# Half products for two more pairs of query tiles in each of two attention patterns, with the mask making moved

**Profile.** How to read it: one execution, slowest core, us unless ns; L and a number is a source line. 1 busy time by engine, 2 the same in 40 slices (tenths; PEclk the granted TensorE clock), 3 DMA queues, 4 the chain that set the end, 5 groups by cost and what they waited for, 6 DMA issues and landing times.

```text
span 1601.4 us, 24025 instructions
## 1 busy us (share of the span) xinstructions
PE 1519.1 (95%) x9279; PEld 860.4 (54%) x9279; DVE 617.9 (39%) x1433; ACT 444.2 (28%) x1246; POOL 132.6 (8%) x286
## 2 busy tenths in 40 slices
PE   9999989999999898899999999999999999898897
PEld 6877777643333333334987877866643333233332
DVE  4679993322222132124633544544421322122123
ACT  3488872211111121112144142231311111111112
POOL 1222231100000000001001202230000000000000
PEclk9999999999999999999999999999999999999999
DMA  9668877799999999999544957697899999999996
GB/s 343 216 199 265 257 215 320 254 424 414 426 425 426 428 425 428 427 424 400 196 147 155 330 198 237 185 279 290 338 423 381 428 425 425 428 426 425 429 424 261
DMA packets 112621, 542.37 MB, mean 339 GB/s; under 512 B 9452, under 2 KB 34228, under 8 KB 80242
## 3 DMA queue, kind: packets, MB, share of 16 engines
q1 hardware_dynamic: 95414, 485.20, 75.3%
q0 software_dynamic: 16800, 55.53, 11.2%
q10 hardware_dynamic: 316, 0.37, 0.1%
HBM read 524.81 MB, written 16.45 MB: 338 GB/s over the span
## 4 chain that ended last, share of the span: by engine, by line
PE 63%; DMA 21%; DVE 9%; ACT 4%; issue 2%; SPq 1%; POOL 0%; DVEq 0%; ACTq 0%
PE bank L1145 19%; DMA ring<-in_moe_w_gate_up 15%; PE bank L1550 10%; PE bank L1167 10%; DMA arena<-in_moe_w_gate_up 4%; PE bank L1479 3%; PE bank L957 3%; PE bank L1452 3%; PE bank L1570 3%; PE bank L1130 2%; PE bank L1845 2%; PE bank L1156 2%; DVE arena L2747 1%; ACT arena L2223 1%; PE bank L1182 1%
## 5 line engine op out<-in xcount | busy, mean ns | idle before, releaser
L1145 PE MATMUL bank<-ring,arena 128*64 128x512 f32 x1536 | 349.0, 608 | 34.2 <-DMA ring<-in_moe_w_gate_up 34.2
L1145 PEld LDWEIGHTS bank<-ring,arena 128*64 128x64 f32 x1536 | 115.2, 140 | 263.3 <-issue 257.1
L1550 PE MATMUL bank<-hT,ring 128*128 128x264 f32 x928 | 222.0, 392 | 0.0
L2582 DVE TENSOR_TENSOR arena<-arena,bank 128x512 f32<-128x512 f32 x32 | 34.4, 1074 | 427.7 <-ACT arena L1973 427.7
L1550 PEld LDWEIGHTS bank<-hT,ring 128*128 128x128 f32 x928 | 172.1, 191 | 31.2 <-issue 3.2
L1167 PE MATMUL bank<-ring,arena 128*32 128x512 f32 x1536 | 169.8, 593 | 3.6 <-ACT arena L1976 2.0
L1973 ACT ACTIVATE arena<-bank 128x512 f32<-128x512 f32 x32 | 19.1, 597 | 439.9 <-PE bank L1145 439.9
L1145 PE MATMUL bank<-arena 128*64 128x512 f32 x512 | 113.4, 593 | 10.7 <-DMA arena<-in_moe_w_gate_up 10.7
L2523 DVE SCALAR_TENSOR_TENSOR arena<-arena 128x1024 f32<-128x1024 f32 x30 | 38.5, 1284 | 179.3 <-ACT arena L1984 179.3
L1167 PEld LDWEIGHTS bank<-ring,arena 128*32 128x32 f32 x1536 | 50.3, 110 | 105.9 <-issue 101.1
L2513 DVE TENSOR_TENSOR X<-X,bank 128x512 f32<-128x512 f32 x128 | 80.5, 681 | 42.9 <-PE bank L1156 42.9
(11 more groups left out here) (389 smaller groups left out, 1744.7 us busy)
## 6 DMA issues: line engine op xcount, KB each, us to landing
ring<-in_moe_w_gate_up SPq DMA_DIRECT2D x56, 2048.0 KB, 25.4
ring<-in_moe_w_down SPq DMA_DIRECT2D x44, 2048.0 KB, 25.9
ring<-in_moe_w_gate_up SPq DMA_DIRECT2D x76, 1024.0 KB, 19.4
arena<-in_moe_w_gate_up SPq DMA_DIRECT2D x28, 2048.0 KB, 26.3
ring<-in_attn_qkv SPq DMA_DIRECT2D x18, 2048.0 KB, 11.6
arena<-in_moe_w_down SPq DMA_DIRECT2D x28, 1024.0 KB, 25.8
ring<-in_ssm_in_proj SPq DMA_DIRECT2D x10, 2048.0 KB, 13.3
arena<-in_cache_kv_w POOLq DMA_DIRECT2D x20, 512.0 KB, 7.9
```

What stands on the lines that cost most here:

```text
L1145: mm = pe.matmul(bank[j][e * SLOTS:(e + 1) * SLOTS, :], Xg[:, 4 * half + k, 2 * (p % 2) + e, :], weights(2 * half + e, p)[:, k, j * DE:(j ...
L1550: mm = pe.matmul(bank[i % 2][:, 0:T], wv[:, k, (i % 4) * P:(i % 4 + 1) * P], hT[:, k, :], start=(n == 0), stop=(n == DT - 1))
```

**Timings so far.**

| what | before |
|---|---|
| time, median of 3 (lowest to highest) | 1603.29 us (1602.67 to 1606.75) |
| the profiled execution: its time, its span | 1603.47 us, 1601.4 us |
| busy: TensorE, VectorE, ScalarE, GpSimd | 95%, 39%, 28%, 8% |
| the seven pairs: first and last product begin | 762.3 us, 812.2 us |
| first scores masked by VectorE: second, third pattern | 927.72 us, 1035.52 us |

**Computes.**

```python
qkv = (h @ w_qkv).reshape(nb, L, N_ATTN_GROUPS, 3, ATTN_HEADS, ATTN_HEAD_DIM)
for g, (window, dil) in enumerate(ATTN_PATTERNS):   # (128, 1), (512, 4), (2048, 16)
    q, k, v = qkv[:, :, g, 0], qkv[:, :, g, 1], qkv[:, :, g, 2]
    o, lam = band_attention(to_strided(q, dil), to_strided(k, dil), to_strided(v, dil), window // dil)
    outs.append(from_strided(o, dil))
    lams.append(from_strided(lam, dil))
y = combine_groups(outs, lams).reshape(nb, L, ATTN_WIDTH)
return y.astype(h.dtype) @ w_out, rows
```

**Change tried.** Query tiles 4 to 7 of the second and of the third pattern are made as two pairs with half products. For them VectorE makes weight sums and adds, and one job on cached keys is done ahead of the weight sums of a pattern, and one behind the adds of each pair. The sums of tokens move from an area that the second pattern needs to the residual's rows, the partial products have one buffer instead of two, and the weight sums of the later pairs lie in score buffers. In the first pattern the masks of the second and third pattern, which VectorE made ahead of the second pair's weight sums, are made behind the adds of the first two pairs. A pair of the later patterns is written in the lane order that its pattern wants.

```diff
-PAIRED = tuple(range(2, 2 * DT, 2))
+PAIRED = tuple(24 * g + i for g in range(3) for i in range(4 if g else 2, DT if g else 2 * DT, 2))
...
-        x_sums = yT.rearrange("p k t -> p (k t)").rearrange("p (s k t) -> p s k t", s=4, k=DT // 2)
-        spare_rows = rows_in.rearrange("p s d -> p (s d)")
-        w_sums = spare_rows[:, 0:3 * D].rearrange("p (b s k n) -> p b s k n", b=2, s=3, k=DT // 2)
-        partial = spare_rows[:, 3 * D:3 * D + 6 * HT_].rearrange("p (b s t) -> p b s t", b=2, s=3)
+        masks = [m(3 * P), m(P), m(P)]
+        x_sum4 = m(DT // 2, T // 2)
+
+        idle_rows = X.rearrange("p t d -> p (t d)")
+        x_sums = [idle_rows[:, s * DT // 2 * HT_:(s + 1) * DT // 2 * HT_].rearrange("p (k t) -> p k t", k=DT // 2)
+                  for s in range(3)] + [x_sum4]
+        partial = idle_rows[:, 3 * DT // 2 * HT_:(3 * DT // 2 + 3) * HT_].rearrange("p (s t) -> p s t", s=3)
+        w_room = [[rows_in.rearrange("p s d -> p (s d)")[:, b * 12 * P:(b + 1) * 12 * P] for b in range(2)],
+                  [sm.rearrange("p a b c -> p (a b c)"), pT.rearrange("p a b c d -> p (a b c d)")]]
...
-            q, r = bank[(i // 2 + 1) % 2], bank[i // 2 % 2]
+            first = (i // 2 + (i < 24)) % 2
+            q, r = bank[first], bank[1 - first]
             return q[:, 0:HT_], r[:, 0:HT_], r[:, 2 * P:2 * P + HT_]
 
+        def w_sum(i, s):
+
+            room = w_room[i >= 24][PAIRED.index(i) % 2].rearrange("p (s k n) -> p s k n", s=3, k=DT // 2)
+            return room[:, s]
+
         def projected(i, r):
 
-            return (qT if i < DT else kT)[:, i % DT, r * HT_:(r + 1) * HT_]
+            row = (qT if i % 24 < DT else kT)[:, i % DT, :]
+            if i < 24:
+                return [(row[:, r * HT_:(r + 1) * HT_], lambda x: x)]
+            j0, j1 = (0, HT_ // LANES) if r == 0 else (HT_ // LANES, LQ)
+            lanes = (row[:, 0:TP].rearrange("p (l j) -> p l j", l=LANES)[:, :, j0:j1],
+                     lambda x: x[:, 0:LANES * (j1 - j0)].rearrange("p (j l) -> p l j", l=LANES))
+            return [lanes, (row[:, TP:T], lambda x: x[:, TP - HT_:HT_])] if r else [lanes]
...
-                if i >= 2:
+                if i > 24 and i - 2 in PAIRED:
+                    pe.wait_ge(s_cv, ADD0 + 3 * PAIRED.index(i - 2) + 3)
+                elif i >= 2:
...
             def qkv_pair(i, jobs):
 
-                n = i // 2 - 1
+                n = PAIRED.index(i)
                 q, r, p = partial_banks(i)
                 summed = SUM0 + 8 + 4 * (n - 1)
                 if i % 4 == 0:
...
 
                 if n:
                     pe.wait_ge(s_cv, ADD0 + 3 * n)
-                else:
-                    pe.wait_ge(q_e, i - 1)
+                pe.wait_ge(q_e, i - 1 if i - 2 not in PAIRED else i - 2)
                 product(q, quarter_of(i, 0, 0), tokens_of(0, 0)).then_inc(s_prj, 1)
                 pe.wait_ge(q_e, i)
                 pe.wait_ge(s_xdt, summed + 2 if n else SUM0 + 3)
-                product(r, quarter_of(i, 0, 1), x_sums[:, 0]).then_inc(s_prj, 1)
+                product(r, quarter_of(i, 0, 1), x_sums[0]).then_inc(s_prj, 1)
                 if jobs:
                     rows_job(*jobs[0])
                 pe.wait_ge(s_zc, COPY0 + 3 * n + 1)
                 pe.wait_ge(s_xdt, summed + 3 if n else SUM0 + 5)
-                product(q, w_sums[:, n % 2, 0], x_sums[:, 1], True).then_inc(s_prj, 1)
+                product(q, w_sum(i, 0), x_sums[1], True).then_inc(s_prj, 1)
                 pe.wait_ge(s_zc, COPY0 + 3 * n + 2)
                 pe.wait_ge(s_xdt, summed + 3 if n else SUM0 + 6)
-                product(r, quarter_of(i, 1, 1), x_sums[:, 3], True).then_inc(s_prj, 1)
+                product(r, quarter_of(i, 1, 1), x_sums[3], True).then_inc(s_prj, 1)
                 pe.wait_ge(s_zc, COPY0 + 3 * n + 3)
                 pe.wait_ge(s_xdt, summed + 3 if n else SUM0 + 7)
-                product(q, w_sums[:, n % 2, 1], x_sums[:, 2], True).then_inc(s_prj, 1)
+                product(q, w_sum(i, 1), x_sums[2], True).then_inc(s_prj, 1)
                 if jobs:
                     rows_job(*jobs[1])
                 pe.wait_ge(s_cv, ADD0 + 3 * n + 1)
                 product(p, quarter_of(i, 1, 0), tokens_of(0, 1)).then_inc(s_prj, 1)
                 pe.wait_ge(s_cv, ADD0 + 3 * n + 2)
                 pe.wait_ge(s_xdt, summed + 4 if n else SUM0 + 8)
-                product(q, w_sums[:, n % 2, 2], tokens_of(1, 1), True).then_inc(q_p, 2)
+                product(q, w_sum(i, 2), tokens_of(1, 1), True).then_inc(q_p, 2)
...
-            for i in range(2):
-                qkv_tile(i)
-            for i in PAIRED:
-                j = i - DT - 1
-                qkv_pair(i, ((0, j), (0, j + 1)) if j > 0 else None)
-                if i == DT:
-                    pe.wait_ge(c_v, 1)
-                    rows_job(0, 0)
             for g in range(NGRP):
-                for t in range(DT if g else 0):
+                for t in range(4 if g else 2):
                     qkv_tile(24 * g + t, (g - 1, 2 * DT) if g == NGRP - 1 and t == 0 else None)
-                    if t < 2:
+                    if g and t < 2:
                         lagging(g - 1, DT + t)
                     elif g == 1 and t == 2:
                         sums_to_lanes()
+                for i in range(4 if g else 2, DT if g else 2 * DT, 2):
+                    j = i - DT - 1
+                    qkv_pair(24 * g + i, ((g, j), (g, j + 1)) if j > 0 else None)
+                    if i == DT:
+                        pe.wait_ge(c_v, 1)
+                        rows_job(g, 0)
                 for t in range(DT if g else 0):
                     qkv_tile(24 * g + DT + t)
                     rows_job(g, t)
                 for t in range(DT):
                     scores(g, t)
                     if g == 0 and t == 0:
-                        rows_job(0, DT - 1)
+                        rows_job(g, DT - 1)
...
             def copy_pair(i, jobs):
 
-                n = i // 2 - 1
+                n = PAIRED.index(i)
                 q, r, p = partial_banks(i)
-                parts = partial[:, n % 2]
-                if n >= 2:
-                    act.wait_ge(s_cv, ADD0 + 3 * (n - 1))
+                parts = partial
+                if n:
+                    act.wait_ge(s_cv, ADD0 + 3 * n)
                 act.wait_ge(s_prj, PART0 + 6 * n + 1)
                 act.activation(parts[:, 0], q, ACT.Copy).then_inc(s_zc, 1)
                 act.wait_ge(s_prj, PART0 + 6 * n + 2)
...
                     copy_rows(*jobs[1])
                 act.wait_ge(q_p, i + 2)
                 act.wait_ge(s_cv, ADD0 + 3 * n + 3)
-                act.activation(projected(i, 1), q, ACT.Copy).then_inc(q_e, 2)
+                for out, part in projected(i, 1):
+                    ins = act.activation(out, part(q), ACT.Copy)
+                ins.then_inc(q_e, 2)
...
             def weights_landed(i):
                 slot = (STREAM_SLOT[1] + i // 4) % RING
-                v.wait_ge(loads[1][slot], 16)
-                if i // 2 - 1 >= 2:
-                    v.wait_ge(q_p, i - 2)
+                v.wait_ge(loads[1][slot], 16 * (i // 4 // RING + 1))
+                n = PAIRED.index(i)
+                if n >= 2:
+                    v.wait_ge(q_p, PAIRED[n - 2] + 2)
 
             def weight_sums(i, step):
                 b11, b12, b21, b22 = (quarter_of(i, r, c) for r in range(2) for c in range(2))
-                t2, t3, t4 = (w_sums[:, (i // 2 - 1) % 2, j] for j in range(3))
+                t2, t3, t4 = (w_sum(i, j) for j in range(3))
...
+            def added(i, r, x, y):
+                for out, part in projected(i, r):
+                    ins = v.tensor_tensor(out, part(x), part(y), ALU.add)
+                ins.then_inc(s_cv, 1)
+
             def add_pair(i):
-                n = i // 2 - 1
+                n = PAIRED.index(i)
                 q, r, p = partial_banks(i)
-                parts = partial[:, n % 2]
+                parts = partial
                 v.wait_ge(s_zc, COPY0 + 3 * n + 3)
                 v.wait_ge(s_prj, PART0 + 6 * n + 4)
-                v.tensor_tensor(projected(i + 1, 0), r, parts[:, 2], ALU.add).then_inc(s_cv, 1)
+                added(i + 1, 0, r, parts[:, 2])
                 v.wait_ge(s_prj, PART0 + 6 * n + 5)
-                v.tensor_tensor(projected(i + 1, 1), q, parts[:, 1], ALU.add).then_inc(s_cv, 1)
+                added(i + 1, 1, q, parts[:, 1])
                 v.wait_ge(s_prj, PART0 + 6 * n + 6)
-                v.tensor_tensor(projected(i, 0), p, parts[:, 0], ALU.add).then_inc(s_cv, 1)
+                added(i, 0, p, parts[:, 0])
...
-            v.wait_ge(s_const, 9)
-            v.tensor_copy(mask[:, 0, 0:1], mask[:, 0, 0:1]).then_inc(a_mv, 1)
-            dist, rest, apart = pT[:, 0, 0, 0, :], pT[:, 0, 1, 0, :], sm[:, 0, 0, 0:P]
-            for g in range(1, NGRP):
+            def strided_mask(g):
```

(104 more changed lines are left out.)

**Estimate beforehand.** TensorE was taken to bound the attention stage's projections, running almost without a gap. A gain of 7.3 us (3.6 + 2.05 + 1.7) against a loss of 7.5 us (2 + 4 + 1 to 2) gave 1603 us, range 1597 to 1609.

**Outcome.** The kernel needs nearly the same time, 0.42% more.

| | before | after |
|---|---|---|
| time, median of 20 runs each | 1604.03 us | 1608.60 us |
| ratio to before, with its 95% interval | | 1.0042 (1.0028 to 1.0056) |
| the profiled execution: its time, its span | 1603.47 us, 1601.4 us | 1607.24 us, 1605.2 us |
| busy: TensorE, VectorE, ScalarE, GpSimd | 95%, 39%, 28%, 8% | 95%, 39%, 28%, 8% |

The change made the kernel slower by 0.42%. The busy shares hide it. What tells is where the attention stage stands at a few points, counted from its first tile. Each number is the start of an instruction of TensorE less the start of that tile (753.12 us before, 750.99 us after; the six profiled executions of this document have it between 750.31 and 756.96 us, so its place by itself says nothing of the change).

What follows compares the result with a forecast made beforehand.

Steps and rivals of the forecast that it cites:

- gain and loss nearly cancel: Whole kernel: 7.3 us off against 7.5 us of loss; chance of a time within 0.3% 0.53.
- The gain, expected 7.3 us: TensorE in the attention stage: 3.6 us from four more pairs, 2.05 us of wait and 1.7 us of low clock saved.
- The wait of 2.05 us for the first add and the low clock behind it: First pattern: masks made behind the adds save the 2.05 us wait, and 1.7 us of clock at 0.58 over 4 us.
- The four later pairs: Query tiles of the second and third pattern: 6.3 us a pair instead of 7.2, so 4 x 0.9 = 3.6 us off.
- The mechanism of the loss: Second and third pattern: sums and adds between VectorE's first three cached-key jobs slide later jobs by some 6 to 9 us.
- The wait by which TensorE pays: New wait of TensorE: 2 us in the second pattern, 4 us in the third.
- the size of the loss: Second and third pattern: 2 and 4 us of new wait plus 1 to 2 us of lower clock, 7.5 us in all.
- 1 to 2 us of lower clock: TensorE behind the new waits of the second and third pattern: 1 to 2 us lost to a lower granted clock.
- Its slower case: Both slides longer: 5 and 7 us of wait, 3.4 us of lower clock, 1611 us; slower by over 0.3% had chance 0.22.
- The reason given for the slide: GpSimd stores new query rows behind requests that wait for slid jobs' buffers; the query releasing VectorE comes some 5 us later.

**Why the prediction failed: the gain came out right in sum, and the loss was put too low.**

The prediction was that gain and loss nearly cancel: 1603 us, no change beyond 0.3%. Measured were 1608.60 us against 1604.03, 0.42% slower. The main cause is that the two pairs of half products in each later pattern put VectorE's sums and adds between its jobs on cached keys (its part of the scores of the sample tokens). The jobs slid, and the first masked scores of the second and third pattern came 5.2 and 7.5 us later than in the kernel with the later pairs undone and all else kept. TensorE stood still for 2.67 and 4.30 us, and what follows a late mask was late too. With VectorE's eight sums and its new order of jobs, but plain tiles in place of the pairs, the kernel took 1609.78 us; with the later pairs undone, 1599.88 us. The difference of 9.9 us is the price of that order without any half product, though not of quite the same slide: there the jobs wait for plain tiles, which end later, and TensorE for 4.36 and 4.16 us.

**The gain, expected 7.3 us.** The trace shows 7.4 us, but the agreement of the sum is luck in part: one term was 0.8 us too low and the other 0.8 us too high. The wait of 2.05 us for the first add and the low clock behind it were put at 3.75 us and gave 4.6 us up to the last scores of the first pattern; the kernel with the later pairs undone was faster than before, at a ratio of 0.9976 (0.9957 to 0.9996). The four later pairs were put at 3.6 us and gave 1.2 + 1.6 = 2.8 us between the scores of one pattern and the first scores of the next.

**The mechanism of the loss** was the forecast one. The first masked scores come right behind the last job, at 926.31 and 1038.31 us. The wait by which TensorE pays was forecast at 2 us in the second pattern and 4 in the third, and was 2.67 and 4.30 us.

**The step that failed is the size of the loss:** 7.5 us forecast, 12.9 us measured (5.2 us in the second pattern's scores, 7.7 us from the third pattern's first scores to the output projection). The waits for the masks were 7.0 us, not 6. What a late mask costs beyond its wait was put at 1 to 2 us of lower clock, and there the sum broke:

- **The stretch behind each wait cost 3.85 us.** From the second to the third scores TensorE took 6.27 and 7.41 us, where it had taken 4.59 and 5.24. The granted clock was 0.57 over 4.0 us behind the one wait and 0.50 over 4.1 us behind the other, near or at the lower of the two levels (1.2 of 2.4 GHz). At full clock that work takes 4.0 x 0.57 and 4.1 x 0.50 us, which makes 1.7 + 2.05 = 3.8 us. The profile before had the rate: 0.58 over 4 us behind a wait of 2.05 us, 1.7 us. The forecast took that once for the gain, and then charged no more than about that once for two new waits. Its slower case had 3.4 us for this, near what came, but with waits of 5 and 7 us that did not come.
- **A full clock would have given back little of it.** In the kernel with GpSimd's store moved ahead the clock was 1.00 behind both (shorter) waits, and the same stretches still took 6.20 and 6.85 us: TensorE waited 1.42 us in each for ScalarE's copy of a value tile, which stands in ScalarE's order behind the exponents of the late masked scores. As far as these two traces can be set side by side, the clock alone was worth 0.1 and 0.6 us. The prediction put nothing for ScalarE.
- **Later waits that the prediction did not have:** 0.56 us for another copy of ScalarE, which waits for GpSimd's store of the key rows, and 0.35 and 0.91 us for the cached values that the sample tokens' softmax sums over. GpSimd requests these behind its stores of the third pattern's key rows, at 293.3 us from the first tile instead of 288.4. With the later pairs undone, 0.73 us of such a wait was there too, and the third pattern lost 1.4 us in all, so about that much of the 12.9 us does not come from the slid jobs. The sum of these terms leaves 0.2 us untraced.

The Trainium skill says of the clock (TensorE: Matmul & The Clock Gate, "What's actually happening") that the array has two states, 1.2 and 2.4 GHz, and goes to the lower when it has been idle. The stretch at 0.50, behind 4.30 us of idle time, agrees.

**The reason given for the slide was half right.** The prediction put it on GpSimd's program order, in which the store of new queries stands behind requests that wait for slid jobs. With the store moved ahead of such requests, the third pattern's wait fell from 4.30 to 0.48 us, but the second pattern's only from 2.67 to 1.97 us, where the first job on new queries came only 1.4 us earlier. There two causes are left, which no run took apart. One is the jobs' own order on VectorE: the request of the new queries waited for a buffer that a slid job frees. The other is the transfer: this request went out 157.3 us from the first tile with the whole change and 157.4 us before, but its job began 8.2 instead of 5.6 us behind it. In that time the queue of the weights moved 1.70 MB with the whole change and nothing before. With the store moved ahead the kernel took 1602.89 us, a ratio of 0.9987 (0.9969 to 1.0006) to the one before. The Trainium skill (PSUM — Partial Sum Buffer, "Engine vs sequencer instructions") calls the queues of ScalarE, VectorE and GpSimd strictly first in, first out; the trace agrees, with the store at 1012.24 us directly behind the key request at 1011.23 us that had waited 6.48 us for VectorE, though ScalarE had copied the rows at 1003.20 us.

**How much of the slide is the place of the jobs.** With the last three jobs of the second pattern and the last two of the third done behind the first masked scores, both waits for VectorE's masks were gone, and the kernel was as fast as before (ratio 1.0001, 0.9985 to 1.0017), 0.41% under the whole change. It did not fall to the 1596 us or so that gain without loss would be (1604 - 7.4): 2.8 us of wait moved to the sample scores, which need the last job, with a clock of 0.65 over the 4.6 us behind it (at most another 1.6 us), and 1.7 us to a copy behind GpSimd's late stores.

What stays open is how the 12.9 us split between VectorE's added work (eight sums of 0.69 us and six adds in each pattern), its waits for products between the jobs, and the slower transfers; no run took one without the others.

**What to carry to other kernels.**

An engine that is 39% busy has little room for more work where its last job ends just ahead of what the bottleneck wants next: look at that instant in the timeline, not at the share. Here the first masked scores began 4.3 and 3.4 us ahead of the second scores before the change, and the later pairs delayed them by 5.2 and 7.5 us. If jobs free buffers for later requests, work put between the first jobs moves the whole chain, down to stores that stand behind the requests in another engine's program order. And a new wait of the matmul engine is priced with the stretch behind it, once for each wait: the clock that the profile shows there, and the other engines that the same event makes late. Here the longer of the two counted, not their sum.

**What the hardware showed unexpectedly.**

Behind waits of 2.67 and 4.30 us the granted clock was 0.57 and 0.50 for about 4 us; behind the wait of 1.97 us in the run with the earlier store no fall was seen (1.00 over the next 4.2 us, in which TensorE was busy for 2.78 us). Yet the stretch from the second to the third scores of the second pattern was as long at 1.00 as at 0.57 (6.20 and 6.27 us), since in the one TensorE waited for ScalarE and in the other it was busy at the lower clock until ScalarE was done.

An add that brings its result into lane order took 0.39 us for 128x132 (mean of 8), where the add in row order took 0.30 us in the first pattern of the same kernel (mean of 21); six adds in a pattern are small beside the slide.
